# Gate matmuls on 64-row halves of the array, and merge weights cast once into scratch, in a streaming-encoder block

**Trace summary.** One profiled execution on the slowest core, in us unless ns is written; L12 is line 12 of the kernel. 1 busy time (PEld: TensorE's weight loads), 2 busy tenths in 40 slices (PEclk: granted clock), 3 DMA queues, 4 the chain that ended last, 5 costly groups with the idle time before them and its releaser, 6 DMA issues.

```text
span 1473.2 us, 23806 instructions; the slowest of 8 cores (1464.2 to 1473.2 us)
## 1 busy us (share of the span) xinstructions
PE 1399.7 (95%) x6624; PEld 637.1 (43%) x6624; DVE 1012.6 (69%) x1535; ACT 872.5 (59%) x1313; POOL 266.0 (18%) x552
## 2 busy tenths in 40 slices
PE   0899999889999999999999999999999999999996
PEld 0444444334444444444444444444444444444442
DVE  3367886668687666787577875878567875877514
ACT  3337787665687347864588446874488545873211
POOL 2111012321222011220112101220012211220013
PEclk9899999999999999999999999999999999999998
DMA  9999678798999963458433763348443674435511
GB/s 203 190 183 203 175 162 148 124 235 223 244 198 243 307 212 119 147 155 304 148 125 141 252 202 131 131 153 272 169 140 126 198 263 148 149 118 186 194 61 71
DMA packets 64720, 263.50 MB, mean 179 GB/s; under 512 B 21712, under 2 KB 21840, under 8 KB 45264
## 3 DMA queue, kind: packets, MB, share of 16 engines
q1 hardware_dynamic: 52608, 215.59, 43.3%
q0 software_dynamic: 11408, 44.30, 19.3%
q10 hardware_dynamic: 576, 2.10, 0.5%
HBM read 262.76 MB, written 39.32 MB: 205 GB/s over the span
## 4 chain that ended last, share of the span: by engine, by line
PE 84%; DMA 8%; issue 3%; DVE 2%; ACT 2%; POOL 1%; DVEq 0%; POOLq 0%; ACTq 0%; SPq 0%
PE bank L674 57%; PE bank L782 9%; PE bank L774 7%; PE bank L818 6%; DMA ring_s<-wada 5%; DMA ring_s<-wm 2%; PE bank L760 2%; PE bank L752 2%; DMA ring_s<-wsc 1%; PE bank L793 0%; PE bank L808 0%; DVE vbuf_s L1096 0%; ACT trb_s L957 0%; ACT L957 0%; PE bank L728 0%
## 5 line engine op out<-in xcount | busy, mean ns | idle before, releaser
L674 PE MATMUL bank<-hT_s,ring_s 128*128 128x512 bf16 x4096 | 904.7, 380 | 8.5 <-DMA ring_s<-wm 7.1
L674 PEld LDWEIGHTS bank<-hT_s,ring_s 128*128 128x128 bf16 x4096 | 400.6, 98 | 493.5 <-issue 14.4
L1096 DVE SCALAR_TENSOR_TENSOR vbuf_s<-rbuf_s,cst_s,vbuf_s 128x512 f32<-128x512 f32 x240 | 179.9, 749 | 114.5 <-ACT vbuf_s L906 81.8
L782 PE MATMUL bank<-prg_s,ring_s 128*128 128x512 bf16 x640 | 148.6, 379 | 1.2 <-DVE prg_s L1149 1.2
L1314 POOL TENSOR_TENSOR merged_s<-ubuf_s,gbuf_s 128x512 bf16<-128x512 f32 x64 | 88.7, 1386 | 191.5 <-DVE gbuf_s L1160 191.2
L818 PE MATMUL bank<-wout_s,merged_s 128*128 128x512 bf16 x484 | 109.2, 379 | 1.0 <-POOL merged_s L1314 1.0
L864 ACT ACTIVATE pbuf_s<-bank 128x512 f32<-128x512 f32 x64 | 38.1, 595 | 116.1 <-PE bank L674 110.8
L774 PE MATMUL bank<-pa_s,ring_s 128*128 128x512 bf16 x448 | 105.8, 379 | 0.0
L1136 DVE TENSOR_TENSOR_SCAN trb_s<-ab_s,hst_s,tib_s 128x512 f32<-128x512 f32 x80 | 102.5, 1281 | 4.7 <-DVE hst_s L1130 0.2
L875 ACT ACTIVATE ubuf_s<-pbuf_s,prm_s 128x512 f32<-128x512 f32 x64 | 51.8, 809 | 83.0 <-DVE pbuf_s L1052 83.0
L782 PEld LDWEIGHTS bank<-prg_s,ring_s 128*128 128x128 bf16 x640 | 62.5, 98 | 77.0 <-issue 1.7
(11 more groups left out here) (138 smaller groups left out, 1757.2 us busy)
## 6 DMA issues: line engine op xcount, KB each, us to landing
ring_s<-wsc SPq DMA_DIRECT2D x82, 1024.0 KB, 7.1
ring_s<-wsc SPq DMA_DIRECT2D x48, 1088.0 KB, 5.2
xb_s<-x SPq DMA_DIRECT2D x59, 512.0 KB, 5.9
ring_s<-wm POOLq DMA_DIRECT2D x16, 1088.0 KB, 14.7
out<-vbuf_s SPq DMA_DIRECT2D x28, 512.0 KB, 5.4
ring_s<-wall POOLq DMA_DIRECT2D x11, 1024.0 KB, 44.6
wsc<-ring_s SPq DMA_DIRECT2D x9, 1024.0 KB, 12.6
wsc<-ring_s SPq DMA_DIRECT2D x8, 1088.0 KB, 9.3
```

The lines of the kernel that those rows point to most:

```text
L674: ins = e.matmul(bk(key)[:, :], lhsT=w[:, o:o + 128], rhs=hT[i % 2][:, kc, :], start=(kc == 0), stop=(kc == 7))
L782: ins = e.matmul(bk(key)[:, :], lhsT=w[:, o:o + 128], rhs=prg[:, i % 2, kc, :], start=(kc == 0), stop=(kc == NRC - 1))
L1096: e.scalar_tensor_tensor(out=vbuf[:, n % 4, :], in0=rbuf[n % 2][:, t:t + TT], scalar=cst[:, C_RGW + 4 * j + t:C_RGW + 4 * j + t + 1], in1= ...
```

**Timings so far.**

| | us |
|---|---|
| median of 3 runs | 1475.55 |
| lowest of them | 1471.89 |
| the profiled execution | 1475.31 |
| its span on the slowest core | 1473.2 |
| TensorE busy in matmuls | 1399.7 (95%) |
| VectorE busy | 1012.6 (69%) |
| ScalarE busy | 872.5 (59%) |
| GpSimd busy | 266.0 (18%) |

**Computes.**

```python
def _rg_lru(v, w_a, b_a, w_x, b_x, lam):
    # v: (B, S, RG_W) conv output; block-diagonal gates over RG_HEADS blocks
    bn, s, w = v.shape
    vh = v.reshape(bn, s, RG_HEADS, RG_HEAD_DIM)
    r = jax.nn.sigmoid(jnp.einsum('bshd,hde->bshe', vh, w_a).reshape(bn, s, w) + b_a)
    i = jax.nn.sigmoid(jnp.einsum('bshd,hde->bshe', vh, w_x).reshape(bn, s, w) + b_x)
    log_a = -LRU_C * r.astype(jnp.float32) * jax.nn.softplus(-lam.astype(jnp.float32))
    a = jnp.exp(log_a)
    bterm = jnp.sqrt(-jnp.expm1(2.0 * log_a)) * (i * v).astype(jnp.float32)
    ...

def reference(...):
    ...
        mod = c_act @ w_ada[l] + b_ada[l]                       # (B, 3D)
        shift, scale, gate = jnp.split(mod, 3, axis=-1)
        h = _rmsnorm(x, g_norm[l]) * (1.0 + scale[:, None, :]) + shift[:, None, :]
        z = h @ w_in[l]                                         # (B, S, P_IN)
        sc_b, sc_c, sc_v, sc_g, rg_v, rg_g, m_a, m_b = jnp.split(z, split_idx, axis=-1)
        u = _causal_dwconv(sc_c * sc_v, sc_conv_w[l], sc_conv_b[l])
        y_a = (sc_b * u * jax.nn.silu(sc_g)) @ sc_w_out[l]       # (B, S, D)
        v = _causal_dwconv(rg_v, rg_conv_w[l], rg_conv_b[l])
        y_rg = _rg_lru(v, rg_w_a[l], rg_b_a[l], rg_w_x[l], rg_b_x[l], rg_lambda[l])
        y_b = (y_rg * jax.nn.silu(rg_g)) @ rg_w_out[l]           # (B, S, D)
        g_a = jax.nn.sigmoid(m_a + b_merge[l, 0])
        g_b = jax.nn.sigmoid(m_b + b_merge[l, 1])
        merged = g_a * y_a + g_b * y_b
        x = x + gate[:, None, :] * (merged @ w_out[l])
    return _rmsnorm(x, g_final)
```

**Patch.** The 1280 recurrent channels are put in another order, in two groups of five blocks. In a group of eight heads, four blocks hold the first 64 channels of two heads each, one in the upper and one in the lower 64 rows; the fifth block (number 0 of its group) holds the last 16 channels of all eight. A gate item now runs pairs of matmuls with 64 rows each, one on rows 0 to 63 into bank bx, one on rows 64 to 127 into bank by; a bank holds one gate in its upper and the other gate in its lower half, which is swapped between the two banks. Four blocks of a group have two pairs each, the fifth has five. ScalarE evacuates each gate in two instructions of 64 rows; the cast of v to bf16 (vb) moves from ScalarE to VectorE, and the copies into cmb go. v has five buffers in place of four, vb seven in place of four.

The merge pieces, the pieces of w_out and three pieces of A are cast by GpSimd's queue from DRAM straight into the bf16 scratch in DRAM (w_out into its own tile), at set places of the queue's order; every tile loads the merge pieces from scratch. The constants LAG, which only order the instructions of an engine, have new values.

```diff
+HALF = NRC // 2
+R_GROUPS = [(n, HALF * h + r) for h in range(2) for n, r in (("rv", 0), ("rv", 1), ("rg", 1), ("rv", 2), ("rg", 2), ("rv", 3), ("rg", 3),
+                                                            ("rv", 4), ("rg", 4), ("rg", 0))]
+G_ORDER = [HALF * h + r for h in range(2) for r in (1, 2, 3, 4, 0)]
+G_AT = {b: g for g, b in enumerate(G_ORDER)}
+NGP = 2 * (2 * 4 + 5)
+
+
+def heads_of(h, p):
+    return 8 * h + 2 * p, 8 * h + 2 * p + 1
+
+
+def rg_channels(b):
+    h, r = divmod(b, HALF)
+    if r:
+        return np.concatenate([np.arange(HD * hd, HD * hd + 64) for hd in heads_of(h, r - 1)])
+    return np.concatenate([np.arange(HD * heads_of(h, p)[side] + 64, HD * heads_of(h, p)[side] + HD) for side in range(2) for p in range(4)])
...
 def from_f32(key):
-    if key[0] in ("ada", "gt") or key[1] == 0:
-        return True
-    return (key[0] == "M" and key[1] == 1) or (key[0] == "A" and key[1] == 2 and key[2] in LATE_A)
+    return key[0] in ("ada", "gt") or (key[0] in "AR" and key[1] == 0)
 
 
 def to_scratch(key):
-    if key[0] in ("ada", "gt") or not from_f32(key):
-        return False
-    if key[0] == "M":
-        return key[1] == 1
-    return key[0] == "R" or key[1] == (2 if key[2] in LATE_A else 0)
+    return key[0] in "AR" and from_f32(key) and not (key[0] == "A" and key[2] in LATE_A)
+
+
+
+AHEAD = [("M", 0), ("M", 1), ("M", 2), ("M", 3), ("wout", 0), ("M", 4), ("M", 5), ("wout", 1), ("M", 6), ("M", 7)] + [("A", j) for j in LATE_A]
+AHEAD_FROM, AHEAD_STEP, AHEAD_LATE = 140.0, 7.0, 290.0
+
+
+def ahead_at(n):
+    return AHEAD_FROM + AHEAD_STEP * n if AHEAD[n][0] != "A" else AHEAD_LATE + 2 * AHEAD_STEP * (n - 10)
+
+
+AHEAD_AT = {key: ahead_at(n) for n, key in enumerate(AHEAD)}
...
+WIDE = {"ya": 8, "yb": 10, "bx": 1.3, "by": 1.3}
...
             elif k == "G":
-                i, j = it[1:]
-                n = 10 * i + j
-                if n == 0:
+                i, g = it[1:]
+                b = G_ORDER[g]
+                h, r = divmod(b, HALF)
+                if (i, g) == (0, 0):
                     e.wait_ge(wg_in, 16)
-                near = NEAR[j]
-                e.wait_ge(made["vb"], max(10 * i + max(near + [j]) + 1, n + 1) if len(near) == 1 else n + 1)
-                for g, name in enumerate(("br", "bi")):
-                    key = (name, i, j)
-                    emptied(e, key)
-                    e.matmul(bk(key)[:, :], lhsT=wg[:, g, 2 * j, :], rhs=vb[n % 4][:], start=True, stop=False)
-                if len(near) == 1:
-                    other = vb[(10 * i + near[0]) % 4]
+                e.wait_ge(made["vb"], 10 * i + (b if r else HALF * h + 4) + 1)
+                w0, first = 13 * h, HALF * h
+                if r:
+                    terms = [(w0 + r - 1, vb_of(i, b)), (w0 + 4 + r - 1, vb_of(i, first))]
                 else:
-                    other = cmb[CMB_SLOT[j]]
-                    e.wait_ge(made["cmb"], cmb_val[(i, j)])
-                for g, name in enumerate(("br", "bi")):
-                    key = (name, i, j)
-                    e.matmul(bk(key)[:, :], lhsT=wg[:, g, 2 * j + 1, :], rhs=other[:], start=False, stop=True).then_inc(full_of(key), 1)
+                    terms = [(w0 + 9 + p, vb_of(i, first + 1 + p)) for p in range(4)] + [(w0 + 8, vb_of(i, first))]
+                kx, ky = ("bx", i, g), ("by", i, g)
+                emptied(e, kx)
+                emptied(e, ky)
+                for m, (w, v) in enumerate(terms):
+                    on, off = m == 0, m == len(terms) - 1
+                    ins_x = e.matmul(bk(kx)[:, :], lhsT=wg[0:64, w, :], rhs=v[0:64, :], start=on, stop=off)
+                    ins_y = e.matmul(bk(ky)[:, :], lhsT=wg[64:128, w, :], rhs=v[64:128, :], start=on, stop=off)
+                ins_x.then_inc(full_of(kx), 1)
+                ins_y.then_inc(full_of(ky), 1)
...
-            elif op == "vb":
-                i, j = args
-                n = 10 * i + j
-                e.wait_ge(made["c0"], n + 1)
-                if n >= 4:
-                    filled(e, ("bi", (n - 3) // 10, (n - 3) % 10))
-                e.activation(out=vb[n % 4][:], in_=vbuf[:, n % 4, :], func=AF.Copy).then_inc(made["vb"], 1)
             elif op == "tr":
-                i, j = args
-                n = 10 * i + j
-                filled(e, ("br", i, j))
+                i, g = args
+                n, b = 10 * i + g, G_ORDER[g]
+                filled(e, ("bx", i, g))
+                filled(e, ("by", i, g))
                 if n >= NG:
                     e.wait_ge(made["prg"], n - NG + 1)
                     e.wait_ge(made["hst"], n - NG + 1)
-                e.activation(out=trb[n % NG][:], in_=bk(("br", i, j))[:, :], func=AF.Tanh, scale=0.5,
-                             bias=prm[:, Q_RBA + j:Q_RBA + j + 1]).then_inc(evac_of(("br", i, j)), 1)
+                e.activation(out=trb[n % NG][0:64, :], in_=bk(("bx", i, g))[0:64, :], func=AF.Tanh, scale=0.5,
+                             bias=prm[0:64, Q_RBA + b:Q_RBA + b + 1])
+                e.activation(out=trb[n % NG][64:128, :], in_=bk(("by", i, g))[64:128, :], func=AF.Tanh, scale=0.5,
+                             bias=prm[64:128, Q_RBA + b:Q_RBA + b + 1]).then_inc(made["tr"], 1)
             elif op == "ti":
-                i, j = args
-                n = 10 * i + j
-                filled(e, ("bi", i, j))
-                e.activation(out=tib[n % NG][:], in_=bk(("bi", i, j))[:, :], func=AF.Tanh, scale=0.5,
-                             bias=prm[:, Q_RBX + j:Q_RBX + j + 1]).then_inc(evac_of(("bi", i, j)), 1)
+                i, g = args
+                n, b = 10 * i + g, G_ORDER[g]
+                e.activation(out=tib[n % NG][0:64, :], in_=bk(("bx", i, g))[64:128, :], func=AF.Tanh, scale=0.5,
+                             bias=prm[64:128, Q_RBX + b:Q_RBX + b + 1]).then_inc(evac_of(("bx", i, g)), 1)
+                e.activation(out=tib[n % NG][64:128, :], in_=bk(("by", i, g))[0:64, :], func=AF.Tanh, scale=0.5,
+                             bias=prm[0:64, Q_RBX + b:Q_RBX + b + 1]).then_inc(evac_of(("by", i, g)), 1)
...
+            elif op == "vb":
+                i, j = args
+                n = 10 * i + j
+                e.wait_ge(made["c0"], n + 1)
+                if n >= NVB:
+                    gates_done(e, n - NVB)
+                e.tensor_copy(out=vb_of(i, j)[:], in_=v_of(i, j)).then_inc(made["vb"], 1)
...
-            elif op == "cmb":
-                i, j = args
-                n = 10 * i + j
-                for jj, rows in ((j + 1, slice(64, 128)), (j - 1, slice(0, 64))):
-                    if jj in CMB_SLOT:
-                        e.wait_ge(made["vb"], n + 1)
-                        if jj == j + 1 and (i, jj) in cmb_prev:
-                            filled(e, ("bi",) + cmb_prev[(i, jj)])
-                        e.tensor_copy(out=cmb[CMB_SLOT[jj]][rows, :], in_=vb[n % 4][rows, :]).then_inc(made["cmb"], 1)
...
-                if key in (("M", 0, 4), ("M", 0, 6)):
-                    hf = key[2] // 2 - 2
-                    na = 4096 // RUN
-                    e.wait_ge(made["xn1"], 2 * hf + 2)
-                    e.dma_start(out=wout[:].rearrange("p k n -> p (k n)").rearrange("p (a n) -> p a n", n=RUN)[:, hf * na:hf * na + na, :],
-                                in_=wout_d[:, hf * na:hf * na + na, 0:RUN]).then_inc(wout_in, 16)
                 if key[0] in ("ada", "gt"):
                     src = wada_d[key[1] + (4 if key[0] == "gt" else 0)][:, :, 0:RUN]
-                elif key[0] == "M":
-                    src = wm_d[key[2]][:, :, 0:MROW]
                 else:
                     src = wall_d[piece_id(key)][:, :, 0:RUN]
-                nco = MCOLS if key[0] == "M" else 4096
-                e.dma_start(out=slots[slot][:, 0:nco].rearrange("p (a n) -> p a n", a=4096 // RUN), in_=src).then_inc(ring_cast[slot], 16)
+                e.dma_start(out=slots[slot][:, 0:4096].rearrange("p (a n) -> p a n", a=4096 // RUN), in_=src).then_inc(ring_cast[slot], 16)
+            elif op == "ahead":
+                name, j = args
+                na = 4096 // RUN
+                if name == "wout":
+                    e.wait_ge(made["xn1"], 2 * j + 2)
+                    e.dma_start(out=wout[:].rearrange("p k n -> p (k n)").rearrange("p (a n) -> p a n", n=RUN)[:, j * na:j * na + na, :],
+                                in_=wout_d[:, j * na:j * na + na, 0:RUN]).then_inc(wout_in, 16)
+                    continue
+                p = piece_id((name, 0, j))
+                src = wm_d[j][:, :, 0:MROW] if name == "M" else wall_d[p][:, :, 0:RUN]
+                nco = MCOLS if name == "M" else 4096
+                e.dma_start(out=wsc_d[p][:, 0:nco].rearrange("p (a n) -> p a n", a=na), in_=src).then_inc(saved[p], 16)
...
-    wg = np.zeros((128, 2, NGP, 128), f)
-    for g, key in enumerate(["rg_w_a", "rg_w_x"]):
-        wh = np.asarray(inp[key][0], f)
-        full = np.zeros((RGW, RGW), f)
-        for h in range(16):
```

(131 more changed lines are left out.)

48 lines of the change are left out of this document (21 added, 27 removed).

**Effect.** The edit cost 1.8% of the run time.

| | before | after |
|---|---|---|
| median, us | 1472.65 | 1499.82 |
| ratio after / before | | 1.0181, 95% interval 1.017 to 1.0192 |
| span of the profiled execution, us | 1473.2 | 1501.3 |
| TensorE matmuls busy, us | 1399.7 | 1402.0 |
| ScalarE busy, us | 872.5 | 940.3 |

A forecast was written before the change was run, and what follows sets the result against it. The prediction took TensorE to bound the kernel where the gates run, its matmuls filling all 160 us of the steady stretch. From 1475.5 us it took 14 us for gates and 11 us for merge weights: 1450 us, range 1434 to 1471 us.

The forecast's parts named there:

- both terms of the sum: Whole kernel: 14 us less from half-height gates and 11 us less from casting merge weights ahead, taken from 1475.5 us.
- the merge term: Around the first merge: casting weights ahead into scratch gives back some two thirds of 15.7 us, 11 us.
- the 15.7 us lost around the first merge: From 260 to 330 us: TensorE runs 252 matmuls where 325 would fit, about 15.7 us lost.
- the old waits: Around the first merge before the change: TensorE waits 6.9 us for merge weights and 4.0 us for residual gate weights.
- The gate term: Gate matmuls: 13 slots in place of 20 save 24.1 us if the halves overlap; 14 us counted.
- 0.164 us a change: Gate items: emptying the array costs up to 0.164 us at each height change, 26.2 us in all, cancelling the gain.
- nothing or less: Gates: the half-height matmuls gain nothing or lose time; chance 0.25.
- Neither becomes the bound: ScalarE and VectorE, busy 99 to 119 of 160 us in the steady stretch, take added work without becoming the bound.
- The named way to a slower kernel: Gates: the halves do not overlap, 26 slots for 20, 21 us more, about 1496 us; slower kernel given 0.07.

**Why the prediction was wrong.**

- **The main cause.** The kernel took 1499.8 us, 27 us more than before, where 1450 us was forecast. Merge weights went from f32 in DRAM to bf16 in DRAM and from there into the ring, ahead of the first merge. That issues the eight casts earlier and closer together, from 152 to 225 us instead of 188 to 292, and adds one load of 1088 KB for each piece between 130 and 340 us, where the DMA engines were already busy for 0.81 of the time; with it they were busy for 0.98, TensorE waited 28.8 us for loads there, and four of the five waits over 2 us were followed by matmuls that ran in part at half clock. With the gate change alone the kernel took 1483.7 us, 0.56% over the kernel before; with both parts 1.81% over it: the merge part costs 18 us on top of the gates. Alone it cost 2.54%, 37 us. Bringing only an eighth of each added load, with the rest of the weights left out, gave 11 of the 18 us back.
- **The step that failed: both terms of the sum had the wrong sign, the merge term by most.** Forecast were 11 us gained by the merge weights and 14 us by the gates; measured were 18 us lost by the first and 8 us by the second. The prediction said that casting ahead gives back 11 us of the 15.7 us lost around the first merge, "but the transfers were already dense there". It took out the old waits, which did go (6.9 and 4.0 us), and put no price on the copy: a write to DRAM and a read back for each piece, in a stretch with few spare transfers. Its own window row, 0.86 of the DMA engines' time from 260 to 330 us, was the row to price it from.
- **The gate term in the steady tiles: next to nothing gained.** Predicted: 24.1 us if the halves overlap, 14 us after discounting for a cost at each change of height. The halves do overlap: five blocks take 13 slots of TensorE's time in place of 20. But each change between full and half height costs about 0.1 us, 20 times a tile: 2 us of the 7 x 2 x 0.2155 = 3.0 us that a tile saves. Waits for ScalarE of up to 0.4 us and small gaps can make up most of the rest, and the steady tile went from 170.94 to 170.78 us. The Trainium skill (TensorEngine Tiling (Array Packing), Key Properties) says that changing the tiling mode drains the engine. The trace agrees that a change costs, with 0.31 to 0.32 us between starts where 0.2155 is usual; it does not show a full wait for the matmul before, which lasts 0.38 us by its modelled end, and at each change looked at the weight loads, too, did not run ahead (none for 0.42 us before the first of the new height). Which of the two makes the 0.1 us is open. The prediction's 0.164 us a change was a bound and held; the case that came true, nothing or less, had a chance of 0.25.
- **"Neither becomes the bound" held on average and failed at a place.** ScalarE's busy time in the steady stretch went from 99 to 107 of 160 us, which is no bound. But at the first merge, with the gate change alone, TensorE waited 3.99 us for VectorE to write the last gates' output where it had waited 1.24, and then ran ten matmuls in 4.42 instead of 2.32 us. In all, the gate change alone is 8 us slower than the kernel before, not 14 us faster. How the rest of this loss divides over the first tiles was not taken apart.
- **The named way to a slower kernel did not happen.** It was that the halves do not overlap, 1496 us. The time came out near that figure by chance, for another reason.
- **What stays open.** Casting each piece just before its load gave back 7 of the 18 us; casting into the ring slot and saving from there, with no load of a merge piece from scratch ahead of the first merge, took 1501.2 us (1.65% over the kernel before) and gave back 2, which the intervals do not tell from none. How the loss beyond the loads' bytes divides between late casts, held slots and loads that stand behind waiting ones in SyncE's queue was not settled. For the longest wait, 9.0 us, the trace shows a slow transfer: the load of a recurrent piece had been issued 27 us before TensorE came to wait for it, and took 35.6 us where such a load took 11.5 in the kernel before. With the merge loads later in SyncE's queue one of 1088 KB took 41.4 us to land and, cut to an eighth, still 38.7, so a load's own bytes are not what makes it slow. That order did not answer what the old one cost: moving the merge loads later in that queue made a new wait of 35.3 us and a kernel of 1534 us.

**What to carry to other kernels.**

Casting once into scratch spares a second cast and can still lose if the extra write and read stand in the stretch where transfers are full, as here; price a copy by the DMA share of the stretch that it is put in. With half-height matmuls count the changes of height, not only the slots saved. Putting more of them into one stretch saved changes in the timeline, but the one order tried took 177.6 us a tile instead of 170.8, because TensorE then waited for its banks. Engines that are idle on average must still be checked at the place where another engine waits for their last result.

**What the runs showed of the hardware that was not expected.**

- Two 64-row matmuls on the two halves of the array start within 0.01 us of each other and pairs follow at 0.22 us; the cost sits at the change of height, about 0.1 us each way, and none was seen between two half-height items side by side (pairs at 0.22 us across the border).
- A cast from DRAM to DRAM of 1088 KB landed 64.9 us after its issue when eight were issued within 152 to 225 us, and 23.7 us when they were spread (166 to 284 us); a cast of the same size into SBUF landed after 14.3 us in the kernel before. The transfers around them differ too. Among such casts a load of 136 KB took almost as long to land as one of 1088 KB: 38.7 and 41.4 us, both issued at 217 to 219 us with the merge loads put later in SyncE's queue.
- A 64-row activation takes as long as one of 128 rows (679 and 681 ns for the first gate's tanh), so the two halves of a split by rows took twice the time of the whole.
